# Convolution input products of a hybrid decoder layer: 2050 columns in five pieces of 410

**Trace summary.** How to read it: one execution, slowest core, us unless ns; L and a number is a source line. 1 busy time by engine, 2 the same in 40 slices (tenths; PEclk the granted TensorE clock), 3 DMA queues, 4 the chain that set the end, 5 groups by cost and what they waited for, 6 DMA issues and landing times.

```text
span 947.4 us, 15606 instructions; the slowest of 8 cores (944.7 to 947.4 us)
## 1 busy us (share of the span) xinstructions
PE 896.1 (95%) x5814; PEld 500.9 (53%) x5904; DVE 467.8 (49%) x682; ACT 372.6 (39%) x546; POOL 74.6 (8%) x85
## 2 busy tenths in 40 slices
PE   3999999999999999999999999999999999999980
PEld 2786765459585775555544444444444444444430
DVE  3233455745274455744675444555633333334775
ACT  0203348852655227756642222223322222222663
POOL 4000000000000000000000000000000000000554
PEclk9999999999999999999999999999999999999996
DMA  8996121111200212112141222222572222000684
GB/s 129 159 167 82 23 28 30 23 24 24 46 13 6 41 24 34 24 23 46 23 68 25 43 45 29 39 40 31 93 171 39 39 40 39 1 1 23 205 255 162
DMA packets 21641, 55.81 MB, mean 59 GB/s; under 512 B 1728, under 2 KB 9920, under 8 KB 21184
## 3 DMA queue, kind: packets, MB, share of 16 engines
q0 software_dynamic: 16528, 36.97, 26.6%
q1 hardware_dynamic: 5040, 17.85, 5.9%
HBM read 83.39 MB, written 8.39 MB: 97 GB/s over the span
## 4 chain that ended last, share of the span: by engine, by line
PE 87%; DMA 4%; ACT 3%; issue 3%; DVE 2%; POOL 1%; POOLq 0%; DVEq 0%; SPq 0%; ACTq 0%
PE pp L414 80%; PE pp L607 4%; PE pp L579 3%; DMA xt<-xtok 2%; DMA xO<-xo 1%; ACT ob L811 1%; ACT junk L777 1%; DVE ys L769 1%; POOL ob L826 1%; DVE sd L790 0%; DVE ob L821 0%; ACT PT L585 0%; ACT Uacc L635 0%; ACT sa L784 0%; POOLq L102 0%
## 5 line engine op out<-in xcount | busy, mean ns | idle before, releaser
L414 PE MATMUL pp<-xO,wr 128*128 128x512 bf16 x2363 | 530.4, 379 | 5.4 <-issue 2.4
L414 PEld LDWEIGHTS pp<-xO,wr 128*128 128x128 bf16 x2432 | 234.8, 98 | 280.6 <-issue 4.2
L585 ACT ACTIVATE PT<-pp 128x1024 bf16<-128x1024 f32 x96 | 93.0, 1021 | 95.4 <-PE pp L579 86.7
L414 PE MATMUL pp<-wr,xO 128*128 128x256 bf16 x768 | 88.5, 277 | 15.9 <-DMA xO<-xo 15.9
L414 PEld LDWEIGHTS pp<-wr,xO 128*128 128x128 bf16 x768 | 81.5, 120 | 21.9 <-issue 16.0
L432 DVE CAST V<-pp 128x512 bf16<-128x512 f32 (+1 forms) x70 | 47.8, 683 | 91.5 <-PE pp L414 91.4
L334 POOL DMA_DIRECT2D wr<-ws x54 | 29.0, 537 | 756.5 <-PE pp L414 599.5
L739 DVE TENSOR_TENSOR mS<-pp,gcS 128x512 f32<-128x512 f32 x32 | 22.1, 691 | 116.1 <-PE pp L414 116.1
L628 DVE TENSOR_TENSOR Uacc<-Uacc,pp 128x512 f32<-128x512 f32 x64 | 52.9, 869 | 51.9 <-PE pp L607 51.6
L594 DVE TENSOR_TENSOR PT<-PT,mk_bf 128x1024 bf16<-128x1024 bf16 x96 | 65.4, 691 | 25.5 <-ACT PT L585 23.5
L448 ACT ACTIVATE KT<-pp 128x512 bf16<-128x512 f32 x72 | 41.5, 583 | 76.0 <-PE pp L414 75.8
(11 more groups left out here) (55 smaller groups left out, 663.1 us busy)
## 6 DMA issues: line engine op xcount, KB each, us to landing
wr<-ws POOLq DMA_DIRECT2D x42, 512.0 KB, 6.0
xt<-xtok SPq DMA_DIRECT2D x16, 512.0 KB, 6.5
out<-ob SPq DMA_DIRECT2D x15, 512.0 KB, 3.9
xO<-xo POOLq DMA_DIRECT2D x4, 1024.0 KB, 27.3
xH<-xh POOLq DMA_DIRECT2D x4, 1024.0 KB, 57.1
wr<-ws POOLq DMA_DIRECT2D x8, 384.0 KB, 6.0
wo<-wo POOLq DMA_DIRECT2D x2, 1024.0 KB, 19.7
wr<-ws POOLq DMA_DIRECT2D x4, 256.0 KB, 3.9
```

What stands on the lines that cost most here:

```text
L414: inst = e.matmul(ps[bank][:, c0:c0 + n], lhs[k], rhs[k], start=(k == 0), stop=(k == len(lhs) - 1))
L585: S.add("act", lambda e: e.activation(out=PT[h][:, :], in_=pp[h][:, :], func=AF.Exp), writes=[("PT", h)], banks=[2 * h, 2 * h + 1])
```

**Starting point.**

| what | before |
|---|---|
| median of three runs | 948.56 us |
| the profiled execution: time, span of its slowest core | 949.12 us, 947.4 us |
| granted TensorE clock, core by core | 0.99 |
| TensorE busy | 896.1 us, 95% |
| VectorE, ScalarE, GpSimd busy | 467.8, 372.6, 74.6 us |
| chain that ended last: TensorE, of it L414 | 87%, 80% |

**Reference program.**

```python
def causal_short_conv(u, w):            # u: [B, S, C], w: [3, C]
    up = jnp.pad(u, ((0, 0), (CONV_K - 1, 0), (0, 0)))
    y = w[0] * up[:, 0:s]
    for j in range(1, CONV_K):
        y = y + w[j] * up[:, j:j + s]
    return y

proj = x @ w_in                         # split into q, k, v, gates, h_c, b_c, c_c, g_conv, ...
conv = causal_short_conv(c_c * h_c, conv_w)
y_conv = ((b_c * conv) * silu(g_conv)) @ w_conv_out
merged = sigmoid(gA) * y_conv + sigmoid(gB) * y_att
out = layer_norm(alpha * x + merged @ w_o)
```

**Change tried.** The halo tokens and the own tokens now lie in one tensor `xC` of 32 + 2048 columns, the halo in columns 30 and 31; `xO` is a view of it from column 32. The 2050 columns are computed in five pieces of 410 columns, each with one h chain and one C chain, and the halo's own chain, copy and product are gone. The dependencies of `chS` follow the pieces of 410, and the taps in `sb_jobs` still work on pieces of 512.

```diff
--- before.py
+++ after.py
         NW0 = 5
         o_wr = take(NW0 * 4096)
         wr = [at(f"wr{i}", o_wr + 4096 * i, [128, UW], BF16) for i in range(NW0)]
-        xO = at("xO", take(32768), [128, 8, TOK], BF16)
-        xP = at("xP", take(32), [128, 8, 2], BF16)
+        o_x = take(8 * (TOK + 32) * 2)
+        xC = at("xC", o_x, [128, 8, TOK + 32], BF16)
+        xO = xC[:, :, 32:TOK + 32]
         o_xh = take(32768)
         xH = at("xH", o_xh, [128, 8, TOK], BF16)
         aT = [at(f"aT{i}", take(4096), [128, TOK], BF16) for i in range(3)]
         gb = at("gb_sb", o_t, [128, 2 * DM], F32)
         xt = [at(f"xt{i}", o_t + 8192 + 4096 * i, [128, DM], F32) for i in range(3)]
         ys = [at(f"ys{i}", o_t + 20480 + 4096 * i, [128, DM], F32) for i in range(3)]
-        o_x = o_xh - 32 - 32768
         ys.append(at("ys3", o_x, [128, DM], F32))
         ob = [at(f"ob{i}", o_x + 4096 * (1 + i), [128, DM], F32) for i in range(3)]
         sa = [at(f"sa{i}", o_x + 16384 + 256 * i, [128, 64], F32) for i in range(6)]
         n_U = [("Uacc", h, m) for h in range(2) for m in range(4)]
         n_fin = [("gatt", m) for m in range(4)] + [("rz", 0), ("rz", 1)]
         n_att = n_V[0] + n_KT + n_QT + n_PT + n_U + n_fin + ["mk"]
-        HD = [0] + [2 + 512 * w for w in range(4)]
-        n_conv = [("chS", i, d0) for i in range(NCH) for d0 in HD] + [(k, i) for k in ("hS", "acc", "sg") for i in range(2)]
+        CW = (TOK + 2) // 5
+        n_conv = [("chS", i, c) for i in range(NCH) for c in range(5)] + [(k, i) for k in ("hS", "acc", "sg") for i in range(2)]
         S.over([("aT", 3, h, m) for h in range(2) for m in range(4)], n_xH)
         S.over([("uT", cc, w) for cc in range(7) for w in range(4)], n_xH)
         S.over([("uT", 7, w) for w in range(4)], n_att)
         def hc_jobs(cc):
             u, ch, ci = ("hc", cc), chS[cc % NCH], cc % NCH
 
-            def halo_job():
-                b = cmm(u, 0, xP, slice(0, 2), ["xP"])
-                cmm(u, 128, xP, slice(0, 2), ["xP"], c0=2, b=b)
-                S.add("act", lambda e: e.activation(out=hS[1][:, 0:2], in_=ps[b][:, 0:2], func=AF.Copy), writes=[("hS", 1)], banks=[b])
-                S.add("dve", lambda e: e.tensor_tensor(out=ch[:, 0:2], in0=ps[b][:, 2:4], in1=hS[1][:, 0:2], op=ALU.mult),
-                      reads=[("hS", 1)], writes=[("chS", ci, 0)], banks=[b])
-
-            def h_job(w):
-                b = cmm(u, 0, xO, slice(512 * w, 512 * w + 512), [("xO", w)])
-                S.add("act", lambda e: e.activation(out=hS[w % 2][:, :], in_=ps[b][:, :], func=AF.Copy), writes=[("hS", w % 2)], banks=[b])
-
-            def c_job(w):
-                b = cmm(u, 128, xO, slice(512 * w, 512 * w + 512), [("xO", w)])
-                d0, i = HD[1 + w], w % 2
-                S.add("dve", lambda e: e.tensor_tensor(out=ch[:, d0:d0 + 512], in0=ps[b][:, :], in1=hS[i][:, :], op=ALU.mult),
-                      reads=[("hS", i)], writes=[("chS", ci, d0)], banks=[b])
-
-            return [job(1.0, halo_job)] + [job(8.0, f, w) for w in range(4) for f in (h_job, c_job)]
+            def pieces(i):
+                return ([] if i else ["xP"]) + [("xO", w) for w in range(4) if CW * i - 2 < 512 * w + 512 and CW * i + CW - 2 > 512 * w]
+
+            def h_job(i):
+                b = cmm(u, 0, xC, slice(30 + CW * i, 30 + CW * i + CW), pieces(i))
+                S.add("act", lambda e: e.activation(out=hS[i % 2][:, 0:CW], in_=ps[b][:, 0:CW], func=AF.Copy), writes=[("hS", i % 2)], banks=[b])
+
+            def c_job(i):
+                b = cmm(u, 128, xC, slice(30 + CW * i, 30 + CW * i + CW), pieces(i))
+                S.add("dve", lambda e: e.tensor_tensor(out=ch[:, CW * i:CW * i + CW], in0=ps[b][:, 0:CW], in1=hS[i % 2][:, 0:CW], op=ALU.mult),
+                      reads=[("hS", i % 2)], writes=[("chS", ci, i)], banks=[b])
+
+            return [job(8.0 * CW / 512, f, i) for i in range(5) for f in (h_job, c_job)]
 
         def sb_jobs(cc):
             u, ch, ci = ("gb", cc), chS[cc % NCH], cc % NCH
             w0, w1, w2 = (cst[:, cc * 3 + i:cc * 3 + i + 1] for i in range(3))
 
             def s_job(w):
-                i, d0 = w % 2, HD[1 + w]
+                i, d0 = w % 2, 2 + 512 * w
                 b = cmm(u, 0, xO, slice(512 * w, 512 * w + 512), [("xO", w)])
                 S.add("act", lambda e: e.activation(out=sg[i][:, :], in_=ps[b][:, :], func=AF.Silu), writes=[("sg", i)], banks=[b])
-                cr, ac = [("chS", ci, d0), ("chS", ci, HD[w])], [("acc", i)]
+                cr, ac = [("chS", ci, c) for c in range(5) if CW * c < d0 + 512 and CW * c + CW > d0 - 2], [("acc", i)]
                 S.add("act", lambda e: e.activation(out=acc[i][:, :], in_=ch[:, d0:d0 + 512], func=AF.Copy, scale=w2),
-                      reads=cr[0:1] + ["cst"], writes=ac)
+                      reads=cr + ["cst"], writes=ac)
                 for (o, wt) in ((1, w1), (2, w0)):
                     S.add("dve", lambda e, o=o, wt=wt: e.scalar_tensor_tensor(out=acc[i][:, :], in0=ch[:, d0 - o:d0 - o + 512], scalar=wt,
                                                                               in1=acc[i][:, :], op0=ALU.mult, op1=ALU.add),
             run([job(8.0, k_job, 0, 1 + w), job(8.0, q_job, 0, w)])
             run(v_jobs(0, 0, [p1[1 + 2 * w], p1[2 + 2 * w]]))
         run(v_jobs(0, 2, vpairs(2)[8:16]))
-        S.add("dve", lambda e: e.tensor_copy(out=xP[:, :, :], in_=xH[:, :, TOK - 2:TOK]), reads=[("xH", 3)], writes=["xP"])
+        S.add("dve", lambda e: e.tensor_copy(out=xC[:, :, 30:32], in_=xH[:, :, TOK - 2:TOK]), reads=[("xH", 3)], writes=["xP"])
         run([job(8.0, k_job, 0, 0)])
         run(v_jobs(0, 1, p4[0:2]) + v_jobs(0, 0, p1[0:1]))
         h16 = vpairs(2)[0:8]
```

**Estimate beforehand.** TensorE was taken to bound the kernel from about 443 to 645 us. Saving 3.2 us less 0.3 to 0.8 us returning, net 2.4 to 2.9 us, gave 945.9 us, range 944.6 to 948.7.

**After the run.** New time over old: 1.0031, so close to no change.

The kernel after took 951.65 us, the kernel before 948.65 us on the same chip (medians of 17 runs each); the ratio is 1.0031, 95% interval 1.0023 to 1.0039. It is slower by 3.0 us; the forecast was 945.9 us. The profiled execution took 951.5 us.

The account below looks back on a forecast made before the run.

Parts of the forecast that it names:

- The 16 two-column matmuls per block: In each convolution channel block these matmuls go, saving 0.40 us per block, 3.2 us over eight.
- the fixed part of 16 more full matmuls: In TensorE's convolution stream, 2 to 6 ns per added matmul returns, 0.3 to 0.8 us over eight blocks.
- weight loads that such short matmuls can't hide: In each convolution block, the forecast's reason why the stretch of two-column matmuls took 0.40 us.
- The pieces start at odd places of a row: Convolution reads might cost 22 ns more, 640 matmuls losing 14 us, about 960 us; chance of slower 0.05.
- TensorE bounds the kernel: From about 443 to 645 us: TensorE busy 29.84 of the 30 us from 615, at granted clock 1.00.
- what ScalarE and VectorE gain or lose hardly counts: In the convolution: they are busy only 7.99 and 14.38 of the 30 us from 615.
- Evictions become five for four and a tiny one: Per convolution block: five of 410 columns, 172 ns each on ScalarE; ScalarE and VectorE have room.

**Why the prediction was wrong.**

The main cause: the kernel after lost 4.4 us per core by two waits of TensorE for PSUM banks (each takes up one chain of matmuls and has to be emptied by VectorE or ScalarE before the next) in and right behind the last attention step (2.2 and 2.0 us on the slowest core), and another 1.7 us on most cores at the half clock that followed, against 2.8 us saved by the change itself. In the stretch of the convolution, from the first copy of h to the first gate of the merge, that is 233.1 us for 229.8 before (+3.3 us); the whole kernel took 951.65 us for 948.65. With both waits taken away by reordering alone, all pieces of 410 kept, it took 946.23 us, ratio 0.9973 (0.9962 to 0.9984).

- *The 16 two-column matmuls per block, 0.40 us of TensorE, go, and 0.3 to 0.8 us over all blocks returns as the fixed part of 16 more full matmuls: net 2.4 to 2.9 us.* Right. With the two blocks inside the attention step put back to the old form the other six saved 2.1 us, and without waits all eight saved 2.8 us. The 0.40 us was 25 ns for each tiny matmul. The Trainium skill, "TensorE: Matmul & The Clock Gate", section "Wait — 56ns, not 53.3ns?", says that starts of matmuls never lie closer than about 25 ns however few columns they have. The trace agrees with its 25 ns. The forecast put the stretch down to weight loads that such short matmuls can't hide; which of the two sets the 25 ns, no run here shows.
- *The pieces start at odd places of a row, and reads there might cost.* They don't: with both waits taken away, the 40 matmuls of a quarter of the last attention step run in 7.11 us at full clock whether the quarter starts at column 30 or not, 174 ns from one to the next (7.11 less one matmul's 0.34, over 39), and the kernels without the waits are faster than the one before.
- *From 443 to 645 us TensorE bounds the kernel, and what ScalarE and VectorE gain or lose hardly counts.* This step failed. Its evidence was a window from 615 to 645 us, which stands for six of the eight blocks: eight banks in turn and only convolution work. The first two blocks run inside the last attention step, with four banks in turn, and with the attention's and the softmax denominators' work between the products in VectorE's queue. There it matters which chain holds the bank that comes round next: TensorE waited 2.2 and 2.0 us for banks that VectorE had yet to empty.
- *Evictions become five for four and a tiny one; both engines have room.* True by the sum (busy 467.9 and 372.7 us, as before) and beside the point. The last attention step goes in four quarters, each with convolution chains between its scores and its sums; the number of chains in the step, the attention's own included, went from 26 to 28. Before, the fourth quarter's first chain took a bank that ScalarE's copy of h had emptied, at 466.01 for a start at 469.24 us; after, it took the bank of a C chain whose product began at 469.77 us, because the finalisation of the softmax denominators, ahead of it in VectorE's queue, had waited 3.96 us for ScalarE. The finalisation itself came later than before, its ScalarE operations now standing behind the copy of the quarter's second h chain; the runs don't part that from the change of bank. One product moved ahead of that finalisation removed the wait of 2.2 us on all eight cores (949.21 us in all). Likewise the next stage's first chain met a bank with an attention result still to be added, 2.0 us; other banks first removed that wait alone (949.38 us).
- *Nothing in the forecast allowed for the clock.* Before, the granted clock stayed at 1.00 through this stretch. After, it was 0.51 from 470.5 to 474 us on the slowest core, where some ten matmuls came 0.34 us apart instead of 0.174, and the stretch of the convolution was 1.7 us longer on the six cores where it fell than on the two where it did not.

On the busy share the trace of before gave no warning, but the order did: the fill is interleaved with a fixed rotation of four banks, and the change altered the count of chains per quarter. The Trainium skill, "Perfetto Trace Analysis", section "Matmuls", advises to rotate independent matmul groups through different PSUM banks so that one's eviction overlaps the next one's matmuls. The kernel does so before and after; in these runs the rotation failed to hide an eviction (the emptying of a bank) where that stood behind a long wait in its own engine's queue, 2.2 us of TensorE lost, and hid it again when it was moved ahead of that wait.

**What to carry to other kernels.**

When a change alters how many accumulation chains a stage has, follow the bank rotation by hand through the tightest stage: which chain last used the bank of each quarter's first chain, which engine empties it, and what stands ahead of that eviction in the engine's queue. A window from the quiet middle of a stage does not price its crowded edge. If a change that must save work loses time instead, look for one-time waits at stage borders before doubting the saving; here moving one product and renumbering the banks turned 3.0 us lost into 2.5 us won (951.65 and 946.23 us for about 948.7).

**What the hardware showed beyond that.**

A single gap of TensorE of 2.0 to 2.2 us, after more than 400 us of nearly unbroken work (in the kernel after no wait over 1.0 us on the slowest core from 25 to 467 us), was enough to bring the granted clock down to half on some cores and not on others of the same execution. In the profiled executions that was on six of eight with both gaps, on five with the first alone (the wait for the product), on three with the second alone, on none without. Of the seven runs with the product moved and the banks reordered, which removes both gaps, one that left no trace still had a core with a mean clock of 0.988; where it fell there is not known. TensorE's row behind the first gap in the kernel after, 470.5 to 474 us, on a core where it fell (core 1) and on one where it did not (core 2), busy us and matmuls, clock, DMA share, GB/s:

```profile
470.50:474.00 3.50, 3.50 (x13) 0.57 0.02 5
```

```profile
470.50:474.00 3.50, 3.50 (x22) 1.00 0.01 2
```

In the same 3.5 us one core did 13 matmuls and the other 22. A fall costs 1.7 us a core here, nearly as much as the gap that brought it, and as it can come on any of eight cores and the slowest counts, a gap like these has to be reckoned with at the price of both. What decides on which core it falls was not tried.
